# Mamba-2 stage of a three-block model: the decays as a rounded part plus a remainder, their segment sums as two rounded products, the first pair of them at the head of a tile

### What does this kernel compute?

```python
a = jnp.moveaxis(a.reshape(bsz, n_c, CHUNK, n_h), 3, 1)      # a = A * dt, the log decays
a_cs = jnp.cumsum(a, axis=-1)
l_mat = jnp.exp(_segsum(a))                                  # exp(sum of a over s < j <= l)
y_diag = jnp.einsum("bclhn,bcshn,bhcls,bcshp->bclhp", c_mat, b_mat, l_mat, x)
decay_states = jnp.exp(a_cs[..., -1:] - a_cs)
states = jnp.einsum("bclhn,bhcl,bclhp->bchpn", b_mat, decay_states, x)
...
y_off = jnp.einsum("bclhn,bchpn,bhcl->bclhp", c_mat, states, jnp.exp(a_cs))
y = (y_diag + y_off)...
y = y * jax.nn.silu(z)
yg = yg * lax.rsqrt(jnp.mean(yg * yg, axis=-1, keepdims=True) + NORM_EPS)   # 4 groups of 192
```

### What does the change do?

At the head of the stage DVE writes rounded copies of the constants `after` and `ones` (`exact`), a rounded copy of all decays (`decay_hi`), and, after a wait for these three, the difference (`decay_low`). POOL waits for it and then spreads both, so that there are two instructions of 128 x 1536 per tile. Each of the six products of a tile becomes two fp32r products that are added up in PSUM. The small product stays as it was. The first pair of tile t+1 now stands at the head of tile t on PE, ahead of C B; the other two pairs and the small one stand where all of them stood. The wait of the first pair is now `exps >= RING * t` for both of its products.

```diff
@@ -2171,6 +2171,10 @@
         rest = spare_hi.rearrange("p a t -> p (a t)")[:, 4 * H * P:]
         xdd, state = (rest[:, i * H * DH_C:(i + 1) * H * DH_C].rearrange("p (h c) -> p h c", h=H) for i in range(2))
         cbm, btok = (rest[:, (3 + i) * G * P:(4 + i) * G * P].rearrange("p (g c) -> p g c", g=G) for i in range(2))
+        gm_low = part.sb("gm_low", [P, H, P])
+        left = spare.rearrange("p a t -> p (a t)")[:, 3 * H * P + H * DH_C:]
+        decay_hi, decay_low = (left[:, i * NT1 * H:(i + 1) * NT1 * H].rearrange("p (t h) -> p t h", h=H) for i in range(2))
+        exact = rest[:, 5 * G * P:5 * G * P + 2 * P].rearrange("p (a c) -> p a c", a=2)
         gs = [part.sb(f"gs{s}", [P, 2, H]) for s in range(2)]
         flat = lambda a: a.rearrange("p b (s c) -> p (b s) c", c=P)
         ring = [part.ps(f"ring{s}", [P, 1, 512]) for s in range(2)]
@@ -2180,7 +2184,7 @@
         sums = both_b[:, :, :].rearrange("p b (s c) -> p (b s) c", c=256)[:, 0:3, :]
         small = ring[0][:, 0, 0:2 * H].rearrange("p (a h) -> p a h", a=2)
         S = {n: part.sem(n) for n in (
-            "cleared", "spread_done", "pieces", "exps", "cb_done", "turned", "bt_done", "skipped", "cb_masked",
+            "decay_rounded", "decay_split", "spread_done", "pieces", "exps", "cb_done", "turned", "bt_done", "skipped", "cb_masked",
             "pt_done", "xdt_done", "ready", "cd_done", "outputs", "grown", "state_done", "gated", "squared", "summed", "logs",
             "roots", "scaled", "d")}
         staged, stored = ([part.sem(f"{n}{s}") for s in range(2)] for n in ("staged", "stored"))
@@ -2213,7 +2217,9 @@
             def spread_decay(t):
                 if t >= 1:
                     pool.wait_ge(S["pieces"], RING * t)
-                T(gm, over_heads(mat("upto"), H), spread(decay_of(t), P), ALU.mult).then_inc(S["spread_done"], 1)
+                T(rounded(gm), over_heads(mat("upto"), H), spread(rounded(decay_hi[:, t, :]).bitcast(F32), P), ALU.mult).then_inc(S["spread_done"], 1)
+                T(rounded(gm_low[:, :, :]), over_heads(mat("upto"), H), spread(rounded(decay_low[:, t, :]).bitcast(F32), P), ALU.mult).then_inc(S["spread_done"], 1)
+            pool.wait_ge(S["decay_split"], 1)
             spread_decay(0)
             for t in range(NT1):
                 if t + 1 < NT1:
@@ -2236,15 +2242,18 @@
         def _(pe):
             M = nc.tensor.matmul
 
-            def decays(t):
-                n = RING * t
-                pe.wait_ge(S["spread_done"], t + 1)
-                for b in range(3):
+            def decays(t, batches=range(3)):
+                n = RING * t + 2 * batches[0]
+                pe.wait_ge(S["spread_done"], 2 * t + 2)
+                for b in batches:
                     for i, m in enumerate(("after", "ones")):
                         if t >= 1 or b >= 1:
-                            pe.wait_ge(S["exps"], n - (b > 0))
-                        M(flat(ring[i]), mat(m), gm[:, 4 * b:4 * b + 4, :], start=True, stop=True).then_inc(S["pieces"], 1)
+                            pe.wait_ge(S["exps"], n - 1 if b else RING * t)
+                        M(flat(ring[i]), rounded(exact[:, i, :]), rounded(gm[:, 4 * b:4 * b + 4, :]), start=True, stop=False)
+                        M(flat(ring[i]), rounded(exact[:, i, :]), rounded(gm_low[:, 4 * b:4 * b + 4, :]), start=False, stop=True).then_inc(S["pieces"], 1)
                         n += 1
+                if batches[-1] < 2:
+                    return
                 pe.wait_ge(S["exps"], n - 1)
                 for i, m in enumerate(("ones", "after")):
                     mm = M(small[:, i, :], mat(m), decay_of(t), start=True, stop=True)
@@ -2253,6 +2262,8 @@
             decays(0)
             for t in range(NT1):
                 xs, bs, cs = (stage[t % 2][:, a:b, :] for a, b in ((0, 6), (6, 10), (10, 14)))
+                if t + 1 < NT1:
+                    decays(t + 1, range(1))
                 pe.wait_ge(staged[t % 2], 16 * (t // 2 + 1))
                 if t >= 2:
                     pe.wait_ge(S["logs"], t - 1)
@@ -2267,7 +2278,7 @@
                     mm = nc.tensor.transpose(xt[:, f, :], xs[:, f, :], mat("ident"))
                 mm.then_inc(S["turned"], 1)
                 if t + 1 < NT1:
-                    decays(t + 1)
+                    decays(t + 1, range(1, 3))
                 if t >= 1:
                     group_sums(pe, t - 1)
                 pe.wait_ge(S["ready"], t + 1)
@@ -2385,6 +2396,11 @@
                 dve.wait_ge(S["xdt_done"], t + 1)
                 T(xdd, xdt, spread(gs[t % 2][:, 1, :], DH_C), ALU.mult).then_inc(S["ready"], 1)
 
+            for i, m in enumerate(("after", "ones")):
+                V.tensor_copy(rounded(exact[:, i, :]), mat(m)).then_inc(S["decay_rounded"], 1)
+            V.tensor_copy(rounded(decay_hi), decay[:, :, H_A:]).then_inc(S["decay_rounded"], 1)
+            dve.wait_ge(S["decay_rounded"], 3)
+            T(rounded(decay_low), decay[:, :, H_A:], rounded(decay_hi), ALU.subtract).then_inc(S["decay_split"], 1)
             V.memset(state, 0.0).then_inc(S["state_done"], 1)
             scores(0)
             inputs(0)
```

### Where does the old version spend its time?

The page is one execution under the profiler, slowest core; times in us unless marked ns, Lnnn a source line. Parts: engine busy times, 40 slices in busy tenths (PEclk is TensorE's granted clock), DMA queues, the critical chain, the costliest instruction groups (busy, mean ns, idle before and its releaser), DMA issues. The chain is left out here.

```text
span 4782.2 us, 71380 instructions
## 1 busy us (share of the span) xinstructions
PE 4385.5 (92%) x28765; PEld 3553.0 (74%) x28765; DVE 1961.5 (41%) x2942; ACT 1540.8 (32%) x2764; POOL 427.5 (9%) x360
## 2 busy tenths in 40 slices
PE   7988899987979979899998999999989878999998
PEld 5977789856958858677435788888767676888887
DVE  4544426263245552323443434334442363433333
ACT  3732225243233332311575312212332333221221
POOL 0023400010001100012231000000100001000001
PEclk8999999998989999999999999999999889999999
DMA  3110012212110021111000111111111221111112
GB/s 111 39 56 2 2 36 71 51 52 90 44 36 9 9 77 45 62 40 44 31 9 27 44 49 48 48 48 48 52 32 40 55 48 45 49 48 49 48 48 71
DMA packets 340314, 217.22 MB, mean 45 GB/s; under 512 B 22577, under 2 KB 321873, under 8 KB 339938
## 3 DMA queue, kind: packets, MB, share of 16 engines
q1 hardware_dynamic: 340066, 213.67, 15.5%
HBM read 170.99 MB, written 21.76 MB: 40 GB/s over the span
## 5 line engine op out<-in xcount | busy, mean ns | idle before, releaser
L2982 PE MATMUL ffp_acc<-ff_m_hi_rounded,ffp_w_hi_rounded 128*128 128x512 f32 x1024 | 399.8, 390 | 3.3 <-DVE ff_m_rounded L3051 3.3
L2982 PE MATMUL ffp_acc<-ff_m_hi_rounded,ffp_w_rounded 128*128 128x512 f32 x1024 | 399.5, 390 | 0.0
L2982 PE MATMUL ffp_acc<-ff_m_rounded,ffp_w_hi_rounded 128*128 128x512 f32 x1024 | 399.4, 390 | 0.0
L2982 PE MATMUL ffp_acc<-ff_inner_hi_rounded,ffp_w_hi_rounded 128*128 128x512 f32 x1024 | 398.3, 389 | 0.0
L2982 PE MATMUL ffp_acc<-ff_inner_hi_rounded,ffp_w_rounded 128*128 128x512 f32 x1024 | 398.3, 389 | 0.0
L2982 PE MATMUL ffp_acc<-ff_inner_rounded,ffp_w_hi_rounded 128*128 128x512 f32 x1024 | 398.3, 389 | 0.0
L2993 ACT ACTIVATE ffp_w_hi_rounded<-ffp_w 128x256 fp32r<-128x256 f32 x512 | 189.6, 409 | 441.7 <-DMA ffp_w<-w_mlp_dram 218.1
L3047 DVE TENSOR_TENSOR ffp_w_rounded<-ffp_w,ffp_w_hi_rounded 128x256 fp32r<-128x256 f32 x512 | 216.5, 462 | 136.6 <-ACT ffp_w_hi_rounded L2993 132.4
L2982 PEld LDWEIGHTS ffp_acc<-ff_m_hi_rounded,ffp_w_hi_rounded 128*128 128x128 f32 x1024 | 192.9, 188 | 46.7 <-issue 6.4
L2982 PEld LDWEIGHTS ffp_acc<-ff_m_rounded,ffp_w_hi_rounded 128*128 128x128 f32 x1024 | 192.9, 188 | 40.3
L2982 PEld LDWEIGHTS ffp_acc<-ff_m_hi_rounded,ffp_w_rounded 128*128 128x128 f32 x1024 | 192.9, 188 | 40.0
(11 more groups left out here) (598 smaller groups left out, 9935.0 us busy)
## 6 DMA issues: line engine op xcount, KB each, us to landing
ffp_w<-w_mlp_dram SPq DMA_DIRECT2D x256, 128.0 KB, 2.3
ffp_w<-w_up_dram SPq DMA_DIRECT2D x128, 128.0 KB, 2.2
ffp_w<-w_down_dram SPq DMA_DIRECT2D x128, 128.0 KB, 2.3
mid_w<-w_in_dram SPq DMA_DIRECT2D x104, 128.0 KB, 2.7
pa_w<-w_in_dram SPq DMA_DIRECT2D x72, 128.0 KB, 2.7
pb_w<-w_in_dram SPq DMA_DIRECT2D x68, 128.0 KB, 2.6
p1o_w<-w_out_dram SPq DMA_DIRECT2D x32, 256.0 KB, 4.1
mamba_stage<-b_pool SPq DMA_DIRECT2D x9, 896.0 KB, 5.5
```

Source lines behind the costliest of these rows:

```text
L2982: mm = nc.tensor.matmul(acc[s][:, c, :], rounded(a[:, s, k, :]), rounded(b[:, k, at]), start=(k == 0 and i == 0), stop=(k == KD - 1 and i ...
```

### How long did it take before?

| | |
|---|---|
| median of 3 runs | 4785.92 us (4783.19 to 4791.78) |
| the profiled execution's own time | 4783.93 us |
| its span | 4782.2 us |
| mean granted clock of TensorE | 0.958 |
| PE busy | 4385.5 us, 92% |
| PE weight loads busy | 3553.0 us, 74% |
| DVE busy | 1961.5 us, 41% |
| ACT busy | 1540.8 us, 32% |
| POOL busy | 427.5 us, 9% |

### What was expected?

Bound: the loop of group sums, outputs, growth, DVE's chain, squares, one exponential and small product. Start +7.9, five periods +10 and end +0.5 on 4783.9 us gave 4802.3; 2 us for the median made 4804 us, range 4793 to 4812.

### Did it help?

Change in run time: +0.47%.

The changed kernel takes 4806.26 us (median of 7 runs, 4801.76 to 4815.8), the kernel before 4784.37 us beside it. The ratio is 1.0047 with a 95% interval of 1.0037 to 1.0056: slower, by 22 us or 0.5%. Forecast were 4804 us and slower.

A forecast was written before the change was run, and what follows sets the result against it.

The forecast's parts named there:

- The rounded products are worth nothing in the loop: PE's products beside DVE's chain: rounding saves 2.5 us a tile, counted at zero from tile 3 on.
- The pair costs 0.9 us a tile: Four rounded products on PE between growth and C B: plus 0.9 us a tile, on the loop.
- The second spread lies beside the pair's delay: POOL's second spread, taken at 2.75 us: its delay and the pair's lie side by side, 0.9 us together.
- The start: First tiles, with the split on DVE and C B of tile 0 behind POOL's second turn: +7.9 us at POOL's start at 999.66.
- The clock: PE's gap of about 3.6 us ahead of the small product: group sums of 4.96 to 5.82 us in all five periods.
- The five periods: From POOL's start at 999.66, formerly 98.26 us: 106.1 to 110.5 us with the slow clock, taken as +10.
- the end of the stage: The last tile has no decays and changes only by its sums, 0 to 0.9 us; 0.5 taken.

The follow-up runs named there:

- e1: The changed kernel with the first pair back in its old place on PE, all six rounded products together: 4796.43 us, ratio 1.0020 to the kernel before.
- g2: The kernel before with the small product out of the loop and two buffers for the squares, products in fp32: 4762.69 us, ratio 0.9957.
- h1: g2 with rounded decays, one rounded product per piece and the remainder left out: 4753.90 us, ratio 0.9937 to the kernel before.
- e3: The kernel before with a second spread on POOL into a buffer nothing reads, for which PE waits: 4795.45 us, ratio 1.0021.
- e4: The changed kernel with PE's gaps filled from tile 3 on by 8 and 14 rounded products nothing reads: 4793.57 us, ratio 1.0016 to the kernel before.
- f1: The kernel before with three fp32 products nothing reads in PE's gap ahead of the small product from tile 3 on: 4781.09 us, ratio 0.9990.
- e2: The kernel before with only the first pair moved to the tile's head and its shorter wait, fp32 products, one spread: 4802.52 us, ratio 1.0029.

### Why was the prediction right?

*The rounded products are worth nothing in the loop.* Right. The nearest comparison is e1, which has them in the old order: two of its periods behind sums of 4.96 us are 20.32 us, as with fp32 products in the kernel before. g2 with h1 is the counter-test: the same rounding, one product for one, takes up to 1.5 us from a tile once the products are what the sums wait for. In the start they did give something. POOL's second start came 1.8 us late against 1.95 worked out, and between e3 and e1 the whole start is 8.4 us shorter.

*The pair costs 0.9 us a tile.* Right in place and size: 0.79 us of waiting at the mask in the changed kernel, and 0.42, 0.88 and 1.67 us of period by what stood in the pair.

*The second spread lies beside the pair's delay.* Right in the middle tiles, but the two were not equal as worked out. In e3 the mask starts 8.86 us behind POOL's start, where 9.25 was worked out; by the pair it is 9.22 in e4, where 9.23 was worked out. So the spread alone makes 0.5 us of period (e3) and the two together 0.88 (e4), not the sum. POOL's time on fp32r was the lower bound, 2.75 us.

*The start.* The mechanism was right, its size was not: +11.0 us at the second group sums where 7.9 were worked out. Three terms are short. First, the pair and C B ran at half clock in full, for which I had taken half of the 1.9 us. Second, from the first exponential of tile 1 to POOL's next start it took 4.9 us, not 4.35, since products there and the small one (1.03 us instead of 0.61) were at the slow clock too. By these two POOL's second period came out at 16.9 us instead of 15.4. Third, in POOL's third and fourth turn I let its two instructions run without a break; DVE took its turn between them and the second took 4.27 us, so that in the third turn the pair behind it started 7.03 us behind POOL (976.69 to 983.72) where I had 5.5. That period became 1.3 us longer than worked out and the next 0.4. e3 shows that term by itself.

*The clock.* Right. The five periods took 109.05 us (from the sums at 1012.72 to those at 1121.77), before 98.26, +10.8 where I took +10: 4.4 of it is the pair and 6.4 the clock, by e4 and f1. The seventh sums were at 6.26 instead of 4.96 us, and the end of the stage added 2.4 us where I had 0.5. e4 shows that it is the clock and not the order. I had expected one gap of 3.6 us in every tile; it was 3.60 to 3.62 in three and 2.46 to 2.61 in the other three. At 1029 to 1032, ahead of one of the shorter ones, the granted clock was 0.50, so the pieces took longer and filled part of the gap.

The sum of the stage is 11.0 + 10.8 + 2.4 = 24.2 us, against 18.4: of the 5.8 us too few 3.1 lie in the start, 0.8 in the periods and 1.9 in the end. That the median still came within 2.3 us of the forecast is partly luck: 2 us were added there for the median over the profiled execution, which the seven runs put at 0.4, and the rest is what other stages and other executions vary by.

The rule weighed there, from the Trainium skill ("TensorE: Matmul & The Clock Gate", section "Why this matters for your kernels"), that an idle gap brings the clock to half, agrees with the long waits here: behind 3.6 us the sums took 5.98 to 6.26 us, and in e1 4.95 to 5.13. Behind the shorter ones it does not decide, as the last section shows.

### What carries over to other kernels?

An engine that is busy 90% of the span need not be the one whose work a stage waits for; look in one turn of the loop for what ends last, and price a cheaper instruction at zero if it is not there. Work that is put in front of the critical product costs its own length, even if it only fills an earlier stall. Making TensorE's work cheaper off the path can cost time there, because its wait grows and the clock can fall under the work behind it: 5.2 us in five periods between e3 and e1, though the start gained more. And an instruction added on POOL can be paid by DVE, and by POOL again.

### What did the runs show of the hardware?

- DVE and POOL take turns by whole instructions when DVE reads two SBUF operands. A DVE product of 1.76 us took 2.62 us in e3 and 4.15 us in the earlier trace rows, and a POOL one of 2.75 us became 4.27 when DVE's stood between two of POOL's. A DVE instruction with one operand in PSUM, the mask of C B, took its 0.69 us beside POOL too (e3). The Trainium skill, "GPSIMD Engine Reference", section "Key points", names the contention for DVE instructions with two SBUF inputs; the trace agrees, and adds that POOL pays too when DVE comes between two of its instructions.
- The length of TensorE's wait alone does not say whether the clock falls: at 1.54 us the next sums were slow in four tiles of the kernel before and fast in two with that same wait, in e3 the other way round, and at 2.45 us in e2 slow in two and fast in four. With 0.25 us (f1) and 0.41 to 0.46 us (e4) of waiting they were fast in every middle tile. What decides between the two at equal waits stays open.
- A product on POOL that writes fp32r costs the same 2.75 us as in fp32, and two fp32r products of 512 columns take 0.44 us (ninety fill 20 us) where one in fp32 takes 0.86.
